# Attention folded and taken head by head in an eight-core trunk layer, with one tile's values moved behind the first gathers

## The diff under test

Attention: the factor 1/total, with -lambda for the second component, is put into a 128x64 diagonal (`fold`), and the turn of the probabilities is a product with it, so that both components are added there. The outputs come out as head width x tokens, their mean square is a small product of its own (`head_mean`), and `w_out` is applied by head, each head's contribution scaled and added to `x_mid` on VectorE. `combine` and `turn_a` are gone. The conv share of `w_out` of piece 1 is made in the prologue and added into `x_part`. Tile 4's values are made after those of tiles 5 to 7, on slots up to 9, from a second load of its tokens; the second four row buffers open for gather 14. The prologue's order is a written list. Query weights of pair 0 are loaded once and kept for both pieces; the second load of `norm2_g` is gone; small vectors come in three packed transfers. ScalarE's three steps of a slot are ordered anew except in the last nine slots. Core of the diff:

```diff
+AGAIN, AGAIN_AS = 4, TT
+LATE_VALUES = LATE + [AGAIN]
...
-OPEN = 12
+OPEN = 14
...
-def load_of(s, p):
-    return PAIRS if s and p == 0 else p
...
-    steps = begin(0) + [("exp", s, 0)]
-    for h in range(HEADS):
-        steps += begin(h + 1) + [("turn_probs", s, h), ("copy_probs", s, h)] + [("exp", s, h + 1)] * (h + 1 < HEADS)
-        steps += [("outputs", s, h), ("scale", s, h)]
-    steps += [("combine", s), ("combine_squares", s), ("combine_sums", s)] + [("w_out", s, i) for i in range(4)]
-    steps += [("combine_norm", s), ("turn_a", s), ("copy_a", s)] + [("split_x", AHEAD[2]), ("split_x", AHEAD[3])] * (s == 0) + [("w_out", s, i) for i in range(4, KT)]
-    return steps + [("add_x", s), ("turn_h2", s), ("copy_h2", s)]
...
+        groups = {13: begin(0), 14: soften(0) + begin(1), 15: turn(0) + soften(1), 18: output(0), 19: project(0) + turn(1), 20: begin(2),
+                  21: output(1) + soften(2), 22: begin(3), 23: project(1) + turn(2) + soften(3), 24: output(2), 25: project(2) + turn(3),
+                  28: output(3), 29: project(3) + [("add_x", s)], 32: [("turn_h2", s), ("copy_h2", s)]}
...
-PROLOGUE = prologue()
+PROLOGUE = [
...
+('w_out_conv', 1, 0), ('key', 5, 7), ('w_out_conv', 1, 1), ('turn_k', 4), ('w_out_conv', 1, 2), ('turn_h2', 0), ('copy_h2', 0), ('w_out_conv', 1, 3), ('add_conv', 1), ('query', 0, 0, 0),
...
+('h2', 0), ('turn_k', 5), ('choose', 0, 0, 6)]
...
-    late = [x for n in LATE for x in values_of(n) + [("value_out", n)]]
+    def spread_groups(groups, first, last):
+        for i, steps in enumerate(groups):
+            at[first + (i if i < 4 else 4 + (i - 4) * (last - first - 4) // (len(groups) - 4))] += steps
+    late = [x for n in LATE_VALUES for x in values_of(n)[:4] + [("split_x", AGAIN_AS)] * (n == LATE[2]) + values_of(n)[4:] + [("value_out", n)]]
...
-    spread(late[5:], 1, 8)
-    spread(query_steps(0, 1), 7, 12)
+    at[5] += [("keep_gain",)]
+    spread(late[5:], 1, 10)
+    spread_groups(query_groups(0, 1), 7, 14)
...
-    spread(attention_steps(1), 12, 36)
-    spread(query_steps(1, 0), SLOTS - AHEAD_OF - 9, SLOTS - AHEAD_OF - 1)
+            spread_groups(query_groups(s, p), due - (9 if (s, p) == (0, 2) else 10 if (s, p) == (0, 3) else TOPK - 2), due)
+    for slot, steps in attention_steps(1).items():
+        at[slot] += steps
+    spread_groups(query_groups(1, 0), SLOTS - AHEAD_OF - 11, SLOTS - AHEAD_OF - 1)
...
-    wq_places = wq_pair[:1] * 2 + wq_pair[1:] + [over.sb(f"wq_late{i}", [P, KT, HALF]) for i in range(2)]
+    wq_places = [wq_pair[0], wq_mid, wq_pair[1], over.sb("wq_late", [P, KT, HALF])]
...
-            for half in range(2):
-                for gain, source in ((gain_q, "q_norm_g"), (gain_k, "k_norm_g")):
-                    sp.dma_start(gain[DH * half:DH * (half + 1), :], a[source]).then_inc(small_loaded, 16)
-            for into, source in ((gain_v, "subln_g"), (taps_f, "cf_dw"), (taps_s, "sc_w"), (cols, "cf_cols"), (q_pos, "q_pos")):
-                sp.dma_start(into[:], a[source]).then_inc(small_loaded, 16)
-            sp.dma_start(lam4[:], a["lam_vectors"].unsqueeze(0).broadcast_to([P, 4, DH])).then_inc(small_loaded, 16)
+            sp.dma_start(columns[:], a["columns"]).then_inc(columns_loaded, 16)
+            sp.dma_start(conv_columns[:], a["conv_columns"]).then_inc(conv_columns_loaded, 16)
             conv_weights(2)
             sp.dma_start(w_q[:], a["w_q"]).then_inc(w_q_loaded, 16)
+            sp.dma_start(lam4[:], a["lam_vectors"].unsqueeze(0).broadcast_to([P, 4, DH])).then_inc(lam_loaded, 16)
...
-            sp.wait_ge(*full("query", 0, 0))
-            query_weights(0, 1)
-            sp.wait_ge(seeded, 1)
-            sp.wait_ge(rms2_squared, 1)
-            sp.wait_ge(scaled_ready, 1)
-            sp.dma_start(x_mid[:], a["x_own"][1]).then_inc(x_own_loaded, 16)
-            for n in LATE[:2]:
+            sp.wait_ge(*full("w_out_conv", 1))
+            query_weights(1)
+            sp.wait_ge(*full("value", LATE[0]))
+            tokens(AGAIN_AS)
+            for n in (LATE[1], AGAIN):
                 sp.wait_ge(*full("value", n))
-            query_weights(0, 2)
+            query_weights(2)
             sp.wait_ge(*full("scores", 1, HEADS - 1))
-            query_weights(0, 3)
-            sp.wait_ge(*full("turn_probs", 1, HEADS - 1))
-            sp.dma_start(gain2[:], a["norm2_g"]).then_inc(gain2_loaded, 16)
-            sp.wait_ge(*full("outputs", 1, HEADS - 1))
-            query_weights(1, 0)
+            query_weights(3)
...
-                    pool.wait_ge(*full("value", LATE[2]))
+                    pool.wait_ge(*full("value", LATE_VALUES[-1]))
...
             def turn_probs(s, h):
-                pe.wait_ge(*empty("scores", s, h))
+                pe.wait_ge(fold_ready, s * HEADS + h + 1)
                 begin("turn_probs", s, h)
                 for b in range(CONTEXT[s] // P):
-                    last = pe.transpose(place("turn_probs", s, h)[:, b * P:(b + 1) * P], prob[:, b * P:(b + 1) * P], ident[:])
+                    last = pe.matmul(place("turn_probs", s, h)[:, b * T:(b + 1) * T], prob[:, b * P:(b + 1) * P], fold[h % 2][:], start=True, stop=True)
                 last.then_inc(fills("turn_probs", s, h), 1)
             def outputs(s, h):
                 pe.wait_ge(*empty("turn_probs", s, h))
                 begin("outputs", s, h)
                 blocks = CONTEXT[s] // P
                 for b in range(blocks):
-                    last = pe.matmul(place("outputs", s, h)[:, 0:DV], probT[:, b], values[:, b, h * DV:(h + 1) * DV],
+                    last = pe.matmul(place("outputs", s, h)[:, 0:T], values[:, b, h * DV:(h + 1) * DV], probT[:, h % 2, b],
                                      start=(b == 0), stop=(b == blocks - 1))
                 last.then_inc(fills("outputs", s, h), 1)
-            def combine(s):
-                pe.wait_ge(*empty("outputs", s, HEADS - 1))
-                pe.wait_ge(*empty("outputs", s, HEADS - 2))
-                begin("combine", s)
-                pe.matmul(place("combine", s)[:], ident_dup[:], o_norm[:].rearrange("p h d -> p (h d)"), start=True, stop=True)\
-                  .then_inc(fills("combine", s), 1)
-            def project_out(s, i):
-                job = ("w_out", s)
-                k = W_OUT_STEPS[i]
+            def head_mean(s, h):
+                pe.wait_ge(made, MADE)
+                pe.wait_ge(head_squared, s * HEADS + h + 1)
+                pe.wait_ge(head_copied, s * HEADS + h + 1)
+                for n in range(HALVES):
+                    last = pe.matmul(place("outputs", s, h)[n * T:(n + 1) * T, T:T + 1], o_sq[h % 2][:], mean_col[:], start=True, stop=True)
+                last.then_inc(head_mean_ready, 1)
+            def project_out(job, x, k, first=True, final=True):
+                if first:
+                    begin(*job)
+                for n in range(HALVES):
+                    last = pe.matmul(place(*job)[n * T:(n + 1) * T, 0:HALF], x, w_out[:, k, n * HALF:(n + 1) * HALF], start=first, stop=final)
+                if final:
+                    last.then_inc(fills(*job), 1)
+            def project_head(s, h):
+                pe.wait_ge(w_out_loaded, 16)
+                project_out(("w_out", s, h), mixed_a[:, h], h)
+            def project_conv(s, i):
                 if i == 0:
                     pe.wait_ge(w_out_loaded, 16)
                     pe.wait_ge(conv_out_ready, 2)
-                    begin(*job)
-                if k == 0:
-                    pe.wait_ge(*empty("turn_a", s))
-                x = mixed_a[:, k] if k < HEADS else conv_out[:, k - HEADS, s]
-                for n in range(HALVES):
-                    last = pe.matmul(place(*job)[n * T:(n + 1) * T, 0:HALF], x, w_out[:, k, n * HALF:(n + 1) * HALF], start=(i == 0), stop=(i == KT - 1))
-                if i == KT - 1:
-                    last.then_inc(fills(*job), 1)
+                project_out(("w_out_conv", s), conv_out[:, i, s], HEADS + i, i == 0, i == 2 * CT - 1)
...
+            def head_out(s, h):
+                act.wait_ge(*full("outputs", s, h))
+                if s or h > 1:
+                    act.wait_ge(head_mean_ready, s * HEADS + h - 1)
                 if s:
-                    act.wait_ge(*full("w_out", s - 1))
-                act.wait_ge(*full("turn_a", s))
-                act.activation(mixed_a[:], place("turn_a", s)[:].rearrange("p (h t) -> p h t", h=HEADS)[:, :, 0:T], ACT.Copy, scale=gain_v[:])\
-                   .then_inc(drains("turn_a", s), 1)
+                    act.wait_ge(*full("w_out", s - 1, h))
+                act.activation(o_sq[h % 2][:], place("outputs", s, h)[:, 0:T], ACT.Square).then_inc(head_squared, 1)
+                act.activation(mixed_a[:, h], place("outputs", s, h)[:, 0:T], ACT.Copy, scale=gain_v[:]).then_inc(head_copied, 1)
...
+                act.wait_ge(dotted, g + 1)
+                then(act.activation(at, act_in[:, g % SLOTS:g % SLOTS + 1], ACT.Gelu))
```

(145 more changed lines are left out.)

115 lines of the change are left out of this document (62 added, 53 removed).

## The computation

```python
def reference(x, norm1_g, w_in, ..., peer_wq, peer_keys, peer_u, peer_v):
    x = x + hybrid_mixer(rmsnorm(x, norm1_g), w_in, ...)   # one layer
    x = x + peer(rmsnorm(x, norm2_g), peer_wq, peer_keys, peer_u, peer_v)

def hybrid_mixer(h, ...):
    q, k, v, cf_a, cf_gate, sc_b, sc_c, sc_x = split(h @ w_in)
    p = softmax(rmsnorm(q) @ rmsnorm(k).T * scale + causal)   # 4 heads x 2 components
    a = rmsnorm((p[:, :, 0] - lam * p[:, :, 1]) @ v) * (1 - lam_init)
    u = silu(group_layernorm(conv31(cf_a * sigmoid(cf_gate))))
    c = sc_b * conv3(sc_c * sc_x)
    return concat(a, u, c) @ w_out

def peer(h, ...):      # per token: 8 heads x 16 experts of 16,384
    eid, g = top 16 of the sums of two top-16 lists of (h @ wq) @ keys.T
    act = gelu(sum(u_tab[eid] * h)) * g
    return sum(act * v_tab[eid])
```

## Baseline

| | before |
|---|---|
| median of 3 runs | 586.1 us (585.95 to 586.58) |
| profiled execution, its own time | 585.72 us |
| its span, slowest core | 583.6 us |
| spans of the eight cores | 578.1 to 583.6 us |
| first gather starts on POOL | 146.21 us |
| last wait for gathered rows ends | 576.63 us (557.24 + 19.39) |
| busy: PE / DVE / ACT / POOL | 75% / 54% / 38% / 29% |
| moved by DMA | 172.75 MB, 296 GB/s over the span |
| of it by the gathers | 134.23 MB |

### Its profile

How to read it: one execution, slowest core, us unless ns; L and a number is a source line. 1 busy time by engine, 2 the same in 40 slices (tenths; PEclk the granted TensorE clock), 3 DMA queues, 4 the chain that set the end, 5 groups by cost and what they waited for, 6 DMA issues and landing times.

```text
span 583.6 us, 5694 instructions; the slowest of 8 cores (578.1 to 583.6 us)
## 1 busy us (share of the span) xinstructions
PE 438.4 (75%) x1782; PEld 205.9 (35%) x1782; DVE 313.1 (54%) x777; ACT 223.8 (38%) x581; POOL 170.4 (29%) x168
## 2 busy tenths in 40 slices
PE   5999998899997677859665854856856766666585
PEld 4897876647653323424210310310310211001011
DVE  3746874244641675744773467476358338543433
ACT  4841366321341265673352234224233332422222
POOL 3011122011541343323434232523342433333210
PEclk8999999999999788798966695875765865555589
DMA  7989954523799999999999999999999999999994
GB/s 230 333 266 296 299 155 162 170 66 144 240 296 319 331 304 332 339 329 343 337 342 332 339 327 337 333 339 335 341 336 324 339 342 336 343 335 335 335 340 157
DMA packets 26445, 172.75 MB, mean 296 GB/s; under 512 B 4016, under 2 KB 4272, under 8 KB 8368
## 3 DMA queue, kind: packets, MB, share of 16 engines
q0 software_dynamic: 18432, 134.23, 68.3%
q1 hardware_dynamic: 7840, 38.04, 20.1%
q10 hardware_dynamic: 144, 0.13, 0.2%
HBM read 171.86 MB, written 0.52 MB: 295 GB/s over the span
## 4 chain that ended last, share of the span: by engine, by line
DMA 44%; PE 30%; DVE 13%; ACT 6%; issue 5%; POOL 1%; SPq 0%; ACTq 0%; POOLq 0%; DVEq 0%
DMA rows<-in_table,expert 40%; PE out_ps L773 7%; PE out_ps L898 7%; DVE rows L1411 5%; PE wide_ps L773 3%; DMA wq_late<-in_wq 3%; PE turn_ps L741 2%; PE turn_ps L865 2%; PE turn_ps L810 2%; DMA x_t<-in_x_t 1%; DVE conv L1189 1%; ACT L1100 1%; PE wide_ps L833 1%; PE wide_ps L749 1%; PE wide_ps L793 1%
## 5 line engine op out<-in xcount | busy, mean ns | idle before, releaser
L898 PE MATMUL out_ps<-rows,diag 128*64 128x512 f32 x512 | 195.6, 859 | 116.8 <-ACT diag L1101 116.7
L1411 DVE CUSTOM_DVE_ANT_0 rows<-rows,h 128x1024 f32<-128x1024 f32 x128 | 156.2, 1225 | 143.5 <-DMA rows<-in_table,expert 141.7
L682 POOL DMA_INDIRECT rows<-in_table,expert x128 | 139.9, 1093 | 266.6 <-PE out_ps L898 242.0
L1100 ACT ACTIVATE act_out<-act_in 128x1 f32<-128x1 f32 x128 | 26.0, 203 | 242.3 <-DVE act_in L1411 241.8
L898 PEld LDWEIGHTS out_ps<-rows,diag 128*64 128x64 f32 x512 | 33.9, 171 | 237.7 <-ACT diag L1101 225.3
L1101 ACT ACTIVATE diag<-diag,act_out 128x64 f32<-128x64 f32 x128 | 44.5, 348 | 4.3
L1098 ACT ACTIVATE diag<-ident_dup,gate 128x64 f32<-128x64 f32 x128 | 42.8, 334 | 0.3 <-ACT wide_ps L1043 0.2
L687 POOL TENSOR_TENSOR group_r<-group_r,minus_half 128x8 f32<-128x8 f32 x11 | 21.0, 1905 | 63.0 <-DVE group_r L1229 63.0
L773 PE MATMUL out_ps<-w_hi,x_hi 128*128 128x512 f32 x48 | 20.8, 434 | 5.3 <-DVE w_kv_lo L1294 5.3
L865 PE MATMUL turn_ps<-wq_pair,h2T 128*64 128x256 f32 x160 | 22.4, 427 | 0.0
L741 PE MATMUL turn_ps<-own,w_conv 128*128 128x188 f32 (+2 forms) x160 | 21.5, 295 | 0.2 <-ACT conv_z L946 0.2
(11 more groups left out here) (200 smaller groups left out, 596.3 us busy)
## 6 DMA issues: line engine op xcount, KB each, us to landing
wq_pair<-in_wq SPq DMA_DIRECT2D x3, 2048.0 KB, 9.8
w_conv<-in_w_conv SPq DMA_DIRECT2D x5, 1024.0 KB, 15.8
x_tok<-in_x_tok SPq DMA_DIRECT2D x8, 512.0 KB, 16.9
w_out<-in_w_out SPq DMA_DIRECT2D x1, 4096.0 KB, 15.6
wq_late<-in_wq SPq DMA_DIRECT2D x2, 2048.0 KB, 14.7
w_kv<-in_w_kv SPq DMA_DIRECT2D x7, 512.0 KB, 14.2
x_t<-in_x_t SPq DMA_DIRECT2D x4, 512.0 KB, 12.8
w_q<-in_w_q SPq DMA_DIRECT2D x1, 2048.0 KB, 18.5
```

The costliest lines, as they stand in the source:

```text
L682: pool.indirect_dma_start(rows[b][:], None, table, bass.IndirectOffsetOnAxis(ap=expert[:, g:g + 1], axis=0)).then_inc(gathered[b], 16)
L898: last = pe.matmul(sum_place(g // SLOTS, half), diag[g % DIAGS][:], rows[ROW_PLACE[g]][:, D + half * HALF:D + (half + 1) * HALF], start=Fa ...
L1100: then(act.activation(at, act_in[:, g % SLOTS:g % SLOTS + 1], ACT.Gelu))
L1411: dve.tensor_tensor_reduce(out=row[:, 0:D], in0=row[:, 0:D], in1=h2[g // SLOTS][:], scale=1.0, scalar=0.0, op0=ALU.mult, op1=ALU.add, accu ...
```

## On the chip

Faster: a run takes 1.1% less time than it did.

The changed kernel took 579.98 us in the median of four runs against 586.03 us. The ratio is 0.9886, 95% interval 0.9852 to 0.9919. In two later sittings the same pair gave 0.9843 (0.9817 to 0.9868) and 0.9883 (0.9863 to 0.9904). Both later sittings are recorded as chip 9; the chip of the first is not recorded.

What follows compares the result with a forecast made beforehand. TensorE was taken to bound the start of the gathers, transfers the rest once eight buffers are open. 586.1 - 5 (start) - 6.2 (bytes) + 1.5 (opening stage) = 576.4 us; forecast 576.0, range 569.5 to 581.5 us.

Steps and rivals of the forecast that it cites:

- the gathers start earlier: Prologue, 98 to 146 us: with TensorE nearly full, its reduced work and denser order start gathers about 5 us earlier.
- the denser order: Prologue: a denser order, with the turn of joined heads and its waits off the chain, gives about 2 us.
- the step on the bytes: Gather stage: one query-weight load of 2.1 MB goes, small loads cancel; at 337 GB/s this saves 6.2 us.
- The opening stage: From 146 to 190 us: 5.5 us of added value matmuls and four buffers opening two gathers later cost 1.5 us.
- The step that failed: Gather stage: once eight row buffers are open, transfers are the limit, 0.99 busy at 337 GB/s.
- its way to a slower kernel: Four-buffer stretch: added values and bunched query steps lose 7 us, a stalling prologue 6 us; 588 us, chance of slower 0.05.
- the query steps: Four-buffer stretch: bunched query steps, with added values, delay sums, buffers and expert choices; 2.5 MB or 7 us lost.

## Afterwards

### Why the prediction came out too fast

The forecast was 576.0 us (its own sum gives 576.4), range 569.5 to 581.5, a gain of 10.1 us. Measured were 579.98 us at first, and 579.18 us beside 586.46 us later. By the ratios of the three sittings, 0.9886, 0.9843 and 0.9883, the gain is 6.7, 9.3 and 6.9 us.

The main cause of the gain is two changes of nearly equal size: one projection moved out of the prologue, and one 2 MB load dropped. First, the gathers start earlier, because TensorE, busy 44.89 of the last 48 us ahead of the first gather, was the limit there. The forecast took 5 us: 5.5 us for tile 4's values and 1.1 us for the combine, less 3.6 us for the added conv share, and 2 us by estimate for the denser order. Measured were 6.0 us (144.9 to 138.9 us in the mean of the cores), and with tile 4's values put back in the prologue alone the first gather comes at 144.4 us again and the kernel takes 5.4 us more. So the other edits of the prologue nearly cancel.

Second, 2.1 MB less are moved behind the first gather, 6.2 us at 337 GB/s. With the second 2 MB load of query weights put back alone the kernel took 6.0 us more, and 5.2 us more where piece 1's attention also stood one group of steps to a slot; 6.2 were reckoned. The prices of 5.4, 6.0 and 5.2 us are differences within a sitting, worked out with the 3.0 us that the placement of piece 1's attention costs (below), which was measured in another. Taken by ratios against the three of the changed kernel instead, the values and the load each come out between 4.1 and 6.7 us. Within that the step on the bytes held.

The opening stage was charged 1.5 us, because 5.5 us of matmuls were added where TensorE was busy 39 of 44 us. No such loss showed. Beside the kernel with only the 2 MB load put back, whose opening stage is the changed one's, the one with the values put back issued its first gather 5.1 us later and its 33rd 6.1 us later, so the start won was still there when the opening stage was over. The 5.4 us are even net of the second load of tile 4's tokens, 1.6 us by its 0.5 MB. This term was charged too high, though an error of 1.5 us is within what these differences can tell.

The step that failed is the premise that once eight row buffers (the places that gathered rows land in) are open, the transfers are the limit all the way to the end. It was read from 350 to 560 us, where it holds before and after (0.99 busy, 337 and 336 GB/s). It does not hold from 250 to 285 us, in the attention of piece 1, the second 64 tokens of each core: there the cores fell from 338 to 297 GB/s in the mean, the slowest to 271. The change puts two or three dependent groups of attention steps on slots 19, 21, 23 and 25, so a turn, its copy, exp, `fold`, the next slot's dot, its diagonal and its sum wait for each other through TensorE, ScalarE and VectorE. On the slowest core two slots took 11.2 us (sums at 249.21 and 260.45 us), where 3.1 us a slot keep the transfers fed. With the same steps in the same order, but one group to a slot, transfers were 0.96 to 0.99 busy there on every core and the kernel took 576.18 us against 579.18 us beside it: 3.0 us. The miss was 3.2 us by the ratio of the changed kernel in that sitting, 3.4 us in the first and 0.8 us in the one between. The forecast did name bunched steps as its way to a slower kernel, but for the query steps and the first 50 us; it gave piece 1's attention no term, though the diff shows its new slots.

What stayed in the open. By the pieces, 5.4 and 5.2 to 6.0 us won and 3.0 us lost make 7.6 to 8.4 us, inside the 6.7 to 9.3 us measured; the two small transfers of 256 KB that the change drops from behind the first gather, some 1.6 us by their bytes, were not tried alone. Part of the difference is how uneven the cores are, as the time is that of the slowest. Side by side the mean span of the eight cores fell by 7.8 us, from 581.8 to 574.0 us, and that of the slowest by 6.7 us, from 584.1 to 577.4 us; why the cores drift apart is not shown.

With seven eighths of piece 1's turn and output products left out, and of ScalarE's copy between them, and nothing spread, the kernel took 574.14 us, 2.0 us less than the one with one group to a slot. It got ahead right behind the stretch: from 285 to 300 us it moved 342 GB/s in the mean of its cores where the other moved 308. So the attention, spread out, still costs something; these runs don't tell TensorE's work from ScalarE's.

In the kernel before, a core could also go without a gather for 9.5 us in this stretch, from 259.5 us on, and transfers stayed full, with two 2 MB weight loads issued at 245.76 and 267.50 us. That these loads hid the hole is a reading of the trace; the load put back was issued too late, at 268.30 to 274.69 us, and no run filled the hole with one.

TensorE's clock was low in the stall on the slowest core. After waiting 2.9 us for ScalarE ahead of the sum at 260.45 us it worked from 260 to 270 us at 0.50, the 1.2 GHz level, and the turn of a head's probabilities, 16 records, took 3.61 us there against 1.94 us at 252.68 us. From 265 to 275 us the slowest core of the changed kernel had 0.62, and 0.74 side by side, where the slowest core of the kernel with one group to a slot had 1.00. So the clock was higher with the other placement. How much of the 3.0 us is the clock's was not tried apart from it.

### What to carry to other kernels

Where a pipeline of slots feeds a saturated transfer queue, read the limit for each stretch and not once for the whole stage, above all where other work hangs on the slots. Steps that depend on each other across engines belong on slots of their own: here a round through several engines on one slot held up that slot, and as each engine takes its steps in the order of its program, the next slot's dot and sum waited too. And when bytes are taken out, look at which gaps between gathers they stood beside.

### What the runs showed of the hardware

A switch of ScalarE's function table took 1.28 us, and in the stall two of them stand in one round: at 255.27 us ahead of exp and at 257.78 us ahead of gelu. The copy before the first ends at 255.25 us, 0.02 us ahead of it, and the exp begins at 256.56 us, 0.01 us after its end. The Trainium skill, page "ScalarE: Activation LUTs", section "What ACT_TABLE_LOAD costs", gives about 1283 ns for the load and about 1380 ns of drain besides; this trace agrees on the load and shows no such gap on either side of it, so the measurement decides.

The same kernel's ratio to the kernel before was 0.9886, 0.9843 and 0.9883 in three sittings, in which the kernel before took 586.0, 590.7 and 586.5 us. The last two are recorded with the same chip number, so it is not shown that the difference is the chip's. Effects of 3 us had to be timed side by side.
